# Differential attention: score matmuls of the two halves of a head interleaved, the masks of a query block behind them

**Profile.** How to read it: one execution, slowest core, us unless ns; L and a number is a source line. 1 busy time by engine, 2 the same in 40 slices (tenths; PEclk the granted TensorE clock), 3 DMA queues, 4 the chain that set the end, 5 groups by cost and what they waited for, 6 DMA issues and landing times.

```text
span 3073.0 us, 43236 instructions
## 1 busy us (share of the span) xinstructions
PE 2807.9 (91%) x16832; PEld 2429.9 (79%) x16832; DVE 1563.8 (51%) x2176; ACT 1125.5 (37%) x1309; POOL 1118.4 (36%) x841
## 2 busy tenths in 40 slices
PE   7799998977999999999998689988999899999986
PEld 3687886656787887878878489978889899999975
DVE  1431217753531315313172742366655788888883
ACT  0321223222321213212152433335344677777752
POOL 0454541103454443545433158857637100000021
PEclk6799999988999999999999789989889899999997
DMA  9322222554222222222222424534324599999970
GB/s 342 142 96 96 93 95 92 205 192 151 71 100 89 96 96 82 96 85 94 96 83 100 177 98 178 179 113 147 124 83 168 207 363 352 362 355 359 357 272 18
DMA packets 69953, 499.64 MB, mean 163 GB/s; under 512 B 7664, under 2 KB 9072, under 8 KB 9520
## 3 DMA queue, kind: packets, MB, share of 16 engines
q1 hardware_dynamic: 67680, 492.86, 43.8%
q10 hardware_dynamic: 2128, 4.69, 0.4%
HBM read 496.47 MB, written 1.05 MB: 162 GB/s over the span
## 4 chain that ended last, share of the span: by engine, by line
PE 75%; DVE 11%; issue 6%; ACT 2%; POOL 2%; DMA 0%; DVEq 0%; ACTq 0%; POOLq 0%
PE bank L317 24%; PE bank L319 23%; PE bank L318 23%; POOL wlo L260 2%; PE bank L1067 1%; PE bank L408 1%; PE bank L700 1%; PE bank L2425 0%; PE bank L627 0%; DVE h L661 0%; DVE small L1111 0%; DVE tmp L1691 0%; DVE xm L1134 0%; ACT whi L294 0%; DVE h L1617 0%
## 5 line engine op out<-in xcount | busy, mean ns | idle before, releaser
L260 POOL TENSOR_TENSOR wlo<-raw,whi 128x512 fp32r<-128x512 f32 x836 | 1117.9, 1370 | 1922.8 <-ACT whi L294 1831.1
L317 PE MATMUL bank<-xm,whi 128*128 128x512 f32 (+1 forms) x2432 | 847.7, 349 | 81.8 <-POOL wlo L260 20.8
L294 ACT CAST whi<-raw 128x2048 fp32r<-128x2048 f32 x206 | 392.7, 1907 | 1259.3 <-PE bank L319 1206.9
L318 PE MATMUL bank<-xm,whi 128*128 128x512 f32 (+1 forms) x2432 | 838.6, 345 | 0.0
L319 PE MATMUL bank<-xm,wlo 128*128 128x512 f32 (+1 forms) x2432 | 838.3, 345 | 0.0
L317 PEld LDWEIGHTS bank<-xm,whi 128*128 128x128 f32 x2432 | 478.8, 197 | 144.7 <-issue 33.6
L318 PEld LDWEIGHTS bank<-xm,whi 128*128 128x128 f32 x2432 | 479.3, 197 | 48.8
L319 PEld LDWEIGHTS bank<-xm,wlo 128*128 128x128 f32 x2432 | 478.1, 197 | 50.2
L270 DVE TENSOR_TENSOR wlo<-raw,whi 128x2048 fp32r<-128x2048 f32 x141 | 323.2, 2292 | 40.2 <-ACT whi L310 40.2
L883 DVE TENSOR_TENSOR work<-work,bank 128x512 f32<-128x512 f32 (+1 forms) x88 | 54.5, 620 | 533.4 <-ACT work L868 533.4
L317 PE MATMUL bank<-whi,hid 128*128 128x256 f32 x1024 | 294.9, 288 | 0.0
(11 more groups left out here) (355 smaller groups left out, 3623.4 us busy)
## 6 DMA issues: line engine op xcount, KB each, us to landing
raw<-stream SPq DMA_DIRECT2D x422, 1024.0 KB, 4.8
tmp<-stream SPq DMA_DIRECT2D x48, 1024.0 KB, 4.9
h<-x_t ACTq DMA_DIRECT2D x1, 2048.0 KB, 9.7
out<-work ACTq DMA_DIRECT2D x1, 1024.0 KB, 4.9
work<-constants ACTq DMA_DIRECT2D x1, 320.0 KB, 2.9
tmp<-constants ACTq DMA_DIRECT2D x1, 256.0 KB, 3.6
work<-constants ACTq DMA_DIRECT2D x1, 256.0 KB, 2.8
work<-p_t ACTq DMA_DIRECT2D x1, 256.0 KB, 2.8
```

The source lines that it names most:

```text
L260: last = nc.gpsimd.tensor_tensor(wlo[:, at, part], raw[:, slot, part], whi[:, at, part].bitcast(F32), ALU.subtract)
L294: nc.scalar.copy(whi[:, wslot(n, slot), :], raw[:, slot, :]).then_inc(hi_done, 1)
L317: pe.matmul(out, w_hi, x_hi, start=start, stop=False, skip_group_check=True)
L318: pe.matmul(out, w_hi, x_lo, start=False, stop=False, skip_group_check=True)
```

**Old kernel.**

| | before |
|---|---|
| time, median of three | 3069.9 us |
| profiled execution, its own time | 3074.79 us |
| its span in the trace | 3073.0 us |
| TensorE matmul busy (PE) | 2807.9 us, 91% |
| VectorE / ScalarE / GpSimd busy | 1563.8 / 1125.5 / 1118.4 us |
| chain that ended last, share of PE | 75% |
| mean granted TensorE clock | 0.933 |

**Task.**

```python
def diff_attention(q, k, v, lam):        # q, k: (B,S,8,2,64); v: (B,S,8,128); causal
    def one_block(args):                 # a query block of 128
        qi, blk = args
        s = jnp.einsum('bqhcd,bkhcd->bhcqk', qi, kf) * scale
        causal = kpos[None, :] <= qpos[:, None]
        s = jnp.where(causal, s, neg)
        pr = jax.nn.softmax(s, axis=-1)
        a = pr[:, :, 0] - lam * pr[:, :, 1]
        return jnp.einsum('bhqk,bkhe->bqhe', a, vf)
    o = lax.map(one_block, (qb, jnp.arange(n_blk)))
```

**Change tried.** Per query block, the three score matmuls of half 0 and those of half 1 alternate instead of following one another half by half, and the two mask matmuls come behind all six. The operands, the order of additions for each output, the banks and the semaphores are the same, and so is the number of matmuls.

```diff
                 def scores(i):
                     if i >= 2:
                         pe.wait_ge(s["df_exp"], 4 * (i - 1))
+                    def out(q, c):
+                        return ps(2 * (i % 2) + c)[:, q * 256:q * 256 + (q + 1) * P]
                     for q in range(2):
-                        at = slice(q * P, q * P + P)
+                        at, keys = slice(q * P, q * P + P), slice(0, (q + 1) * P)
+                        for w, x in ((0, 0), (0, 1), (1, 0)):
+                            for c in range(2):
+                                r = slice(c * 64, c * 64 + 64)
+                                pe.matmul(out(q, c), dq[w][r, i, at], dk[x][r, i, keys], start=(w == 0 and x == 0),
+                                          stop=(w == 1), skip_group_check=True)
                         for c in range(2):
-                            r = slice(c * 64, c * 64 + 64)
-                            out = ps(2 * (i % 2) + c)[:, q * 256:q * 256 + (q + 1) * P]
-                            mm3(pe, out, dq[0][r, i, at], dq[1][r, i, at],
-                                dk[0][r, i, 0:(q + 1) * P], dk[1][r, i, 0:(q + 1) * P], True)
-                            last = pe.matmul(out[:, q * P:q * P + P], mask_ident, mask_tri, start=False, stop=True,
+                            last = pe.matmul(out(q, c)[:, q * P:q * P + P], mask_ident, mask_tri, start=False, stop=True,
                                              skip_group_check=True)
                     last.then_inc(s["df_scores"], 1)
```

**Predicted.** The prediction took TensorE to bound the attention stage: 6.0 us from grouping masks plus 1.5 us overlap, less 0.6 us for VectorE and ScalarE, saves about 6.9 us, giving 3063 us, range 3055 to 3069.

**Outcome.** Change in run time: -0.45%.

The changed kernel takes 3057.09 us (median of five executions, 3052.44 to 3059.47) against 3069.73 us for the kernel before in the same rounds: a ratio of 0.9955, 95% interval 0.994 to 0.9969, some 13 us or 0.45% faster. Single executions of one kernel lie up to some 20 us apart, and in the traces, of which each kernel has one, the attention stage begins at 2175 to 2187 us although nothing ahead of it was changed. So causes worth a few us are read here from that stage and not from whole times. The stage is counted from the first score matmul to the first matmul of the next stage's first tile. A score burst is the score matmuls of one head, the first burst those of two; a tile is the 48 matmuls of one projection tile for the next stage.

A forecast was written before the change was run, and what follows sets the result against it.

The forecast's parts named there:

- TensorE sets the pace in this stage: Attention stage: seven score bursts take 30.2 us, TensorE busy for 30.16; what they lose the time loses, unless another engine interferes.
- Grouping the masks: Score bursts: one beginning and end per query block instead of two removes 0.29 us per block, 6.0 us in all.
- Overlap of the halves: Score matmuls: halves on different rows and banks may overlap weight loads and streams, adding 1.5 us of saving.
- VectorE and ScalarE close behind: Attention stage: these engines are only just behind, with a 0.48 us chain through ScalarE's copy; takes 0.6 us off the saving.
- The granted clock: Attention stage: the clock moves within it, and a shift in where it falls can add or hide a few us.
- The way to slower: Score blocks: changing row halves costs like changing to the mask, 8 us more over the bursts, 3078 us; slower had chance 0.08.

**Why the prediction was right, and which of its terms were not.**

The main cause of the 13 us: the score matmuls of a stage that TensorE paces got shorter, 29.6 to 18.3 us in all, and about half of that comes from the grouping of the masks and half from the two row halves working at the same time. A better granted clock in the projection tiles added 5.6 us. A wait for ScalarE grew by 5.8 us, and as other waits shrank, 3.5 us of that were lost.

- **TensorE sets the pace in this stage, so a shorter burst of scores is a shorter stage, unless another engine then holds TensorE up.** Right in direction: stage 106.07 to 92.80 us. The exception came true as well: with both outputs of a head on the same 64 rows the bursts were 5.5 us longer than in the changed kernel, and the stage only 2.1 us.
- **Grouping the masks saves 6.0 us, by half as many beginnings and changes between 64 and 128 rows.** Right. With the masks grouped but both outputs on the same 64 rows, so that nothing can overlap, the bursts take 23.80 us against 29.63: 5.8 us saved, 2.36 us for a head at full clock against 2.99. The page "TensorEngine Tiling (Array Packing)" of the Trainium skill, section "Key Properties", says that a change of tiling mode drains the engine and that different tiles can load and multiply in parallel. The trace fits both: in the kernel before, the steps into and out of a mask were 0.20 and 0.25 us beside 0.11 within a group, and six matmuls on both halves take 0.55 us beside 0.88 on one.
- **Overlap of the halves, 1.5 us.** This term was mis-sized. On different row halves six matmuls of 128 keys take 0.55 us, on one half 0.88; over the stage that is 5.5 us of bursts (23.80 to 18.25).
- **VectorE and ScalarE close behind, 0.6 us.** Mis-sized the other way. The prediction saw ScalarE's copy of a tile in the chain; what stopped TensorE was the square behind that copy, and the wait for it grew from 0.5 to 6.3 us. The square stands behind the exponentials and a copy in ScalarE's order, and those stand behind VectorE's normalisation, which got no faster: where GpSimd works beside it, its first step took 2.59 us before and 2.60 after. With the square moved ahead of the exponentials in the changed kernel the wait disappears, and the stage falls from 92.80 to 80.92 us, the time to 3039.88 us.
- **The granted clock may add or hide a few us.** It added 5.6 us in the projection tiles, and this had been left open, not forecast. At the beginning of the stage the old bursts kept the clock low: with the square put first in the kernel before, so that TensorE waited nowhere near, the first three tiles still took 8.21, 7.28 and 7.02 us at clocks of 0.67 to 0.80. With the new scores the second and third take 5.80 and 5.81 us at 1.00. Later in the stage of the changed kernel the clock falls at waits: with a stop of 2.4 us the next burst ran at 0.50 and took 2.87 us instead of 1.68, and the tile behind it took 7.02 us instead of 5.80. With the square moved these stops are gone, and every tile but the first runs at 1.00. But a stop is not needed: in the kernel before two late tiles took 8.00 and 8.18 us at 0.69 and 0.67, and TensorE's last stop ahead of them ended 16 us before the first. This is the order in one trace of each kernel; what exactly makes the clock fall was not isolated.
- **The way to slower, a change of row half that costs as much as a change to the mask.** It fell: with five changes of half in each block of six matmuls the bursts take 18.25 us, where the kernel before with one change takes 29.63.

The forecast of 3063 us was 6 us too slow. Grouping was sized right; overlap and clock were worth some 10 us more than allowed, the wait for the square cost 5 us more, and other waits gave 2 us. That the time still lay in the range is in part luck: errors of this size stood against each other, and the clock's part had no forecast.

The change is described as an interleaving, but the interleaving did nothing that could be measured. With three matmuls of half 0, then three of half 1, then both masks, bursts and stage were 18.33 and 92.81 us against 18.25 and 92.80. What counts is that no 128-row matmul stands between the halves. Nor does each part's share of the time add up: with the wait in place, grouping alone made the stage 94.90 us and alternation with the masks left ungrouped 92.42, both nearly the full gain, for what the full change saves beyond them it loses again in the wait and the clock. With the wait gone the three states are apart: 96.71 us with the old scores, 88.59 with grouping, 80.92 with both.

**What to carry to other kernels.**

Matmuls on 64 rows of different halves should stand next to each other, with nothing on 128 rows between them; their exact order mattered little here. When a burst on the pacing engine shrinks, look for the wait that was just hidden behind it: here one ScalarE instruction queued behind work that it didn't need, and moving it was worth about as much as the change itself: 11.9 us of the stage beside 13.3, and 17 us by the medians (3057.09 to 3039.88) beside 13. When single executions differ by more than the effect, compare the stage in the traces, and remember that a trace is one execution.

**What the runs showed of the hardware that was not expected.**

With three matmuls of half 0 ahead of three of half 1 in the program, the first two 64-row matmuls in the trace start within 0.04 us of each other and the six take 0.56 us, as when they alternate (0.55). On the same half they start 0.11 us or more apart, and six take 0.88. The trace does not name the half of a matmul, but the second to start can then only be of the free row half, and it goes ahead of the second and third matmul of the busy one. That the instructions did not get another order when the program was built is taken for granted here; no run shows it. The page "TensorE: Matmul & The Clock Gate" of the Trainium skill, part on packing small matmuls, section "The mechanism", says that matmuls start and end strictly in program order; this run, read so, differs, and the measurement decides.

The second surprise is how much was lost around a short stop: in the changed kernel a stop of 2.4 us was followed by 1.2 us lost in the burst (2.87 against 1.68) and 1.2 us in the tile (7.02 against 5.80), about as much again as the stop. With ScalarE's square moved ahead of the exponentials these stops were gone and no tile after the first was slow, but the kernel before had slow tiles without a stop near them (8.00 and 8.18 us), so the stop is not the only way to the lower clock.
